# Six places in place of four for the raw expert weights of a two-layer decoder step

**Profile.** The page is one execution under the profiler, slowest core; times in us unless marked ns, Lnnn a source line. Parts: engine busy times, 40 slices in busy tenths (PEclk is TensorE's granted clock), DMA queues, the critical chain, the costliest instruction groups (busy, mean ns, idle before and its releaser), DMA issues.

```text
span 1623.2 us, 21739 instructions
## 1 busy us (share of the span) xinstructions
PE 1462.0 (90%) x8409; PEld 1184.2 (73%) x8409; DVE 1090.3 (67%) x1346; ACT 704.2 (43%) x648; POOL 245.7 (15%) x318
## 2 busy tenths in 40 slices
PE   7899999999599999998989987998895999999985
PEld 5787788867477777775479966797673777777762
DVE  3526671456598888894759996703556788888955
ACT  3423121422377777762132123213313677777740
POOL 1100120001112222221400012200011112221213
PEclk9999999999799999999989999999996999999998
DMA  9620174242589999997762101552624699999984
GB/s 333 230 71 1 33 258 186 101 160 104 201 317 352 348 350 355 347 343 280 239 196 79 52 1 41 185 185 85 250 100 177 238 344 341 357 349 366 355 318 166
DMA packets 107042, 356.74 MB, mean 220 GB/s; under 512 B 12441, under 2 KB 42169, under 8 KB 90049
## 3 DMA queue, kind: packets, MB, share of 16 engines
q1 hardware_dynamic: 87952, 312.89, 53.0%
q0 software_dynamic: 15456, 38.98, 6.7%
q10 hardware_dynamic: 3553, 3.73, 0.7%
HBM read 343.33 MB, written 28.72 MB: 229 GB/s over the span
## 4 chain that ended last, share of the span: by engine, by line
PE 47%; DVE 22%; DMA 15%; issue 8%; ACT 6%; POOL 1%; DVEq 0%; SPq 0%; ACTq 0%; POOLq 0%
PE ps L701 15%; DMA raw<-in_w_gate_dram 12%; PE ps L1149 8%; PE ps L730 7%; DVE wlo L2039 7%; PE ps L1290 3%; ACT whi L1600 3%; DVE xlo L1809 3%; PE ps L749 2%; DVE wlo L1806 2%; PE ps L1002 2%; PE ps L980 2%; DVE arena L2356 2%; PE ps L955 2%; DVE gb L2356 1%
## 5 line engine op out<-in xcount | busy, mean ns | idle before, releaser
L2039 DVE TENSOR_TENSOR wlo<-raw,whi 128x2048 fp32r<-128x2048 f32 x192 | 435.4, 2285 | 83.0 <-ACT whi L1600 82.8
L1600 ACT ACTIVATE whi<-raw 128x2048 fp32r<-128x2048 f32 x192 | 367.2, 1916 | 157.2 <-DMA raw<-in_w_down_dram 102.7
L1149 PE MATMUL ps<-whi,xhi 128*128 128x512 f32 x768 | 291.2, 406 | 33.8 <-issue 20.8
L1149 PE MATMUL ps<-wlo,xhi 128*128 128x512 f32 x768 | 284.7, 398 | 0.0
L1149 PE MATMUL ps<-whi,xlo 128*128 128x512 f32 x768 | 284.0, 397 | 0.0
L1149 PEld LDWEIGHTS ps<-whi,xhi 128*128 128x128 f32 x768 | 144.0, 191 | 72.0 <-issue 37.7
L1149 PEld LDWEIGHTS ps<-wlo,xhi 128*128 128x128 f32 x768 | 146.2, 190 | 34.6
L1149 PEld LDWEIGHTS ps<-whi,xlo 128*128 128x128 f32 x768 | 146.5, 191 | 32.7
L1806 DVE TENSOR_TENSOR wlo<-raw,whi 128x2048 fp32r<-128x2048 f32 x48 | 108.5, 2286 | 63.4 <-ACT whi L1424 63.3
L1809 DVE TENSOR_TENSOR xlo<-ps,xhi 128x1024 fp32r<-128x1024 f32 (+2 forms) x108 | 107.2, 994 | 61.6 <-ACT xhi L1429 24.6
L701 PE MATMUL ps<-whi,xhi 128*128 128x512 f32 (+1 forms) x400 | 130.4, 408 | 9.7 <-DVE wlo L1806 6.4
(11 more groups left out here) (349 smaller groups left out, 2047.4 us busy)
## 6 DMA issues: line engine op xcount, KB each, us to landing
raw<-in_w_gate_dram SPq DMA_DIRECT2D x66, 1024.0 KB, 8.7
raw<-in_w_up_dram SPq DMA_DIRECT2D x66, 1024.0 KB, 7.3
raw<-in_w_down_dram SPq DMA_DIRECT2D x64, 1024.0 KB, 7.1
raw<-in_w_k_dram SPq DMA_DIRECT2D x8, 1024.0 KB, 7.6
raw<-in_w_v_dram SPq DMA_DIRECT2D x8, 1024.0 KB, 10.4
raw<-in_w_q_dram SPq DMA_DIRECT2D x8, 1024.0 KB, 9.5
whi_rows<-in_cache_mem_k_dram SPq DMA_DIRECT2D x8, 1024.0 KB, 5.0
raw<-in_w_o_dram SPq DMA_DIRECT2D x8, 1024.0 KB, 6.7
```

The lines of the kernel that those rows point to most:

```text
L1149: mm = pe.matmul(ps[:, bank + half, :], x[:, k, :], w[s][:, at:at + 512], start=(k == 0 and n == 0), stop=(k == 2 * k_unit - 1 and n == 2))
L1600: act.activation(whi[s % RING][:, :], raw[r % RING][:, :], ACT.Copy).then_inc(sig("hi_made"), 1)
L2039: dve.tensor_tensor(wlo[s % RING][:, :], raw[r % RING][:, :], whi[s % RING][:, :].bitcast(F32), ALU.subtract).then_inc(sig("lo_made"), 1)
```

**Starting point.**

| what | value |
|---|---|
| median of 3 runs | 1625.68 us |
| the runs | 1624.60, 1625.68, 1627.41 us |
| span of the profiled execution (a time of its own is not recorded) | 1623.2 us |
| TensorE (PE) busy | 1462.0 us, 90% |
| VectorE (DVE) busy | 1090.3 us, 67% |
| ScalarE (ACT) busy | 704.2 us, 43% |
| mean DMA rate | 220 GB/s |

**Computes.**

```python
def hier_moe(x, w_group, b_group, w_router, b_router, w_gate, w_up, w_down):
    ...                                     # logits of 4 groups and of 16 experts
    top_v, top_i = lax.top_k(e_logits, TOP_K_INNER)        # 2 experts within the best group
    ...
    hg = jnp.einsum('md,edf->mef', xf, w_gate)             # w_gate: 16 x 1024 x 512
    hu = jnp.einsum('md,edf->mef', xf, w_up)               # w_up:   16 x 1024 x 512
    hid = jax.nn.silu(hg) * hu * gates.astype(x.dtype)[..., None]
    y = jnp.einsum('mef,efd->md', hid, w_down)             # w_down: 16 x 512 x 1024
```

**Modification.** The expert stages get two further raw places, at words 8448 and 6400 of the arena, so that the six units of one expert have a place each. The first four units of a stage take the ring's places as before; the fifth waits for the last tile of the attention's output product, the sixth for the router's transposes, and from the seventh on a unit waits for the low part of the unit six before it, in place of four. A small table (`passed`) that had lain in these words moves, in bfloat16. The places of the ring are released to what follows the stage by its units 91 to 94 in place of 93 to 96. Two groups of semaphores are merged, with offsets in their waits and no other effect.

```diff
     RING = 4
+    MOE_RING = RING + 2
...
+    def moe_slot(l, k):
+
+        k %= MOE_RING
+        return (MOE_RAW[l] + k) % RING if k < RING else k
...
-            ring_release += [("lo_made", MOE_SPL[u[1]] + j + 1) for j in range(6 * EXPERTS)]
+            last_in_ring = 6 * EXPERTS - MOE_RING
+            ring_release += [("lo_made", MOE_SPL[u[1]] + j + 1) for j in range(6 * EXPERTS - RING)]
+            ring_release += [("lo_made", MOE_SPL[u[1]] + last_in_ring + j + 1) for j in range(RING)]
...
-        passed = area(6400, FURTHER * EXPERTS, "p (j e) -> p j e", p=1, j=FURTHER)
+        passed = area(6100, FURTHER * EXPERTS // 2, p=1).bitcast(BF16).rearrange("p (j e) -> p j e", j=FURTHER)
+        moe_raw = [raw[i][:, :] for i in range(RING)] + [area(8448, UW), area(6400, UW)]
...
                 def expert_load(k, i, w, e):
 
-                    wait_release(sp, rb + k, 12 * i)
-                    slot = (rb + k) % RING
+                    slot = moe_slot(l, k)
+                    if k < RING:
+                        wait_release(sp, rb + k)
+                    elif k == RING:
+                        sp.wait_ge(sig(f"o{l}_mm"), past(f"o{l}_mm") + LASTT)
+                    elif k == RING + 1:
+                        sp.wait_ge(sig(f"lg{l}_tr"), past(f"lg{l}_tr") + 1)
+                    else:
+                        sp.wait_ge(sig("lo_made"), MOE_SPL[l] + k - MOE_RING + 1 + 12 * i)
...
-                    sp.dma_start(raw[slot][:, :].rearrange("p (k n) -> p k n", k=src.shape[1]), src).then_inc(sig(f"raw_landed{slot}"), 16)
+                    sp.dma_start(moe_raw[slot].rearrange("p (k n) -> p k n", k=src.shape[1]), src).then_inc(sig(f"raw_landed{slot}"), 16)
...
             def make_hi_moe(l, k, i):
 
-                r, s = MOE_RAW[l] + k, MOE_SPL[l] + k
-                act.wait_ge(sig(f"raw_landed{r % RING}"), LANDED[r] + 48 * i)
+                slot, s = moe_slot(l, k), MOE_SPL[l] + k
+                act.wait_ge(sig(f"raw_landed{slot}"), LANDED[MOE_RAW[l] + k] + 32 * i)
                 act.wait_ge(sig("split_used"), s - RING + 1 + 12 * i)
-                act.activation(whi[s % RING][:, :], raw[r % RING][:, :], ACT.Copy).then_inc(sig("hi_made"), 1)
+                act.activation(whi[s % RING][:, :], moe_raw[slot], ACT.Copy).then_inc(sig("hi_made"), 1)
...
             def make_lo_moe(l, k, i):
-                r, s = MOE_RAW[l] + k, MOE_SPL[l] + k
+                s = MOE_SPL[l] + k
                 dve.wait_ge(sig("hi_made"), s + 1 + 12 * i)
-                dve.tensor_tensor(wlo[s % RING][:, :], raw[r % RING][:, :], whi[s % RING][:, :].bitcast(F32), ALU.subtract).then_inc(sig("lo_made"), 1)
+                dve.tensor_tensor(wlo[s % RING][:, :], moe_raw[moe_slot(l, k)], whi[s % RING][:, :].bitcast(F32), ALU.subtract).then_inc(sig("lo_made"), 1)
```

More of the change, by code:

```diff
@@ L96, in trunk_kernel, with lands @@
     LANDED = []
-    landed_now = [0] * RING
-    def lands(pieces):
-        slot = len(LANDED) % RING
+    landed_now = [0] * MOE_RING
+    def lands(pieces, slot=None):
+        slot = len(LANDED) % RING if slot is None else slot
         landed_now[slot] += 16 * pieces
         LANDED.append(landed_now[slot])
+    def moe_slot(l, k):
+        k %= MOE_RING
+        return (MOE_RAW[l] + k) % RING if k < RING else k
     def plan(key, dst_split, src, wait_kv=False, pieces=1):
@@ L204, in trunk_kernel @@
         count["spl"] += 6 * EXPERTS
-        for _ in range(6 * EXPERTS):
-            lands(1)
+        for k in range(6 * EXPERTS):
+            lands(1, moe_slot(l, k))
     ring_release = []
@@ L247, in trunk_kernel @@
     share("kv_mm", [("kv_mm", MT), ("kv2_mm", MT)])
+    N_SMALL = {0: 5 + NB, 1: 7}
+    share("small_landed", [("small_landed0", 16 * N_SMALL[0]), ("small_landed1", 16 * N_SMALL[1])])
+    share("small_tr", [("ws_tr", 1), ("hist_tr", 1)])
     for event in ("mv", "rstd"):
@@ L531, in unit_value @@
             return base + k + 1 + 12 * i
-        N_SMALL = {0: 5 + NB, 1: 7}
         GB_LOADS = {}
@@ L808, in small_operands @@
             def small_operands():
-                pe.wait_ge(sig("small_landed0"), 16 * N_SMALL[0])
+                pe.wait_ge(sig("small_landed0"), past("small_landed0") + 16 * N_SMALL[0])
                 for g in range(G4):
@@ L1311, in conv_layer @@
             def conv_layer():
-                pe.wait_ge(sig("small_landed1"), 16 * N_SMALL[1])
+                pe.wait_ge(sig("small_landed1"), past("small_landed1") + 16 * N_SMALL[1])
                 pe.wait_ge(sig("moe0_lo"), past("moe0_lo") + TILES)
@@ L1478, in pooled_copy @@
                 if g == 0:
-                    act.wait_ge(sig("small_landed0"), 16 * N_SMALL[0])
+                    act.wait_ge(sig("small_landed0"), past("small_landed0") + 16 * N_SMALL[0])
                 act.wait_ge(sig("b_mm"), past("b_mm") + g + 1)
@@ L1842, in _ @@
                 make_lo(("wv0", q))
-            dve.wait_ge(sig("ws_tr"), 1)
+            dve.wait_ge(sig("ws_tr"), past("ws_tr") + 1)
             dve.tensor_copy(wsT, ps[:, 4, :].rearrange("p (g n) -> p g n", g=G4)).then_inc(sig("ws_copied"), 1)
-            dve.wait_ge(sig("hist_tr"), 1)
+            dve.wait_ge(sig("hist_tr"), past("hist_tr") + 1)
             for g in range(G4):
@@ L1884, in gate @@
                 if t == 0:
-                    dve.wait_ge(sig("small_landed0"), 16 * N_SMALL[0])
+                    dve.wait_ge(sig("small_landed0"), past("small_landed0") + 16 * N_SMALL[0])
                 m, bias = rows(t), b_rows if t < LASTT else b_rows_s
```

**Estimate beforehand.** In the expert stages, TensorE, the DMA engines and VectorE's split were taken to run near their limits at once. The sum 2 x (6.0 + 4 - 2.1 - 0.5) = 14.8 us faster gave 1611 us, range 1599 to 1624.

**Effect.** The kernel now needs 1.6% less time.

| | before | with the change |
|---|---|---|
| median | 1626.55 us (4 runs, 1624.60 to 1630.09) | 1600.21 us (4 runs, 1600.10 to 1600.44) |
| ratio | | 0.9839, 95% interval 0.9813 to 0.9866 |
| profiled execution: time, span | no time of its own, 1623.2 us | 1600.19 us, 1598.4 us |

What follows compares the result with a forecast made beforehand.

Steps and rivals of the forecast that it cites:

- head start: At each expert stage's start, two further units land in the DMA's idle time: 6.0 us less in the busy part per stage.
- The steady term: In each expert stage's steady part, deeper loads fill DMA gaps, busy share 0.94 to about 0.955 over 280 us: 4 us gained.
- a cap: In each expert stage, TensorE's idle time limits all gains together to about 17 us.
- The gather: At each expert stage's start, the first gather, queued behind five loads, takes 6.3 us and not 4.21: 2.1 us lost.
- meetings of the engines' limits: In each expert stage, a charge of 0.5 us for engines meeting their limits.
- The other side: TensorE's sequence and VectorE's order bind the steady part, earlier loads go unused, gathers come late: about 1630 us; slower, chance 0.08.

**Why the prediction was right in direction and too small.**

The main cause of the measured 26.3 us: in the steady part of each expert stage, the load of a unit waits for the split of the unit six before it, and no longer for that of the unit four before it. With four, a loop through the load (8.8 us for a gate unit), ScalarE (1.9 us) and VectorE's fixed order of work closed once in 19.6 us for each expert; TensorE needs 18.3 us. With the change but the distance put back to four, the kernel took 1625.0 us, beside 1625.9 for the kernel before; with only the steady distance of six and no head start (no two further units loaded in the idle time at a stage's start) it took 1596.3 us; with a distance of five, 1598.4 us.

- **What bounds the steady part.** The prediction named three resources near their limits at once, TensorE, the DMA engines and VectorE behind them. None of them alone set the pace of the kernel before, but the loop through them; with the change TensorE's own work does. The kernel before moved 353 GB/s there at a share of 0.95, and the changed kernel 378 GB/s: the DMA had room. With half the bytes in each load the old four places also gave 18.3 us for each expert, so the load counted by its time from release to landing. With the change, half the bytes left an expert at 18.3 us.
- **The steady term, 4 us per stage: this is the step that failed.** It took the DMA's share from 0.94 to about 0.955 over 280 us and the time in proportion (which gives 4.4 us). No row gave the 0.955. Measured: TensorE's idle time from 480 to 700 us went from 9.3 us to zero; the first expert stage became 16.0 us shorter, and the stretch from the second's first product to the end 13.9 us. Of the 16.0 us, 1.6 are not the loop's: in the kernel before, the last down product of the first stage took 7.35 us at a granted clock of 0.83, and with the change 5.78 us at 1.00. The row for 560 to 580 us had the size: 1.0 us idle in 20, 14 us over 280. The prediction used it for a cap, about 17 us for each stage, and not as the estimate.
- **The head start, 6.0 us per stage.** This step failed too. Two units did land early, but the gain is zero: with the head start alone the kernel took 1630.6 us, 4.7 us above the kernel before. The rates of the two traces fit with that: in the changed kernel (244 - 173) GB/s x 20 us = 1.4 MB more than before went from 420 to 440 us, 0.7 MB less from 440 to 460 us, and 0.5 MB less (305 against 331 GB/s) from 460 to 480 us. The loop, or with the change TensorE, set the pace, and not the bytes left to move.
- **The gather, 2.1 us per stage.** Measured: +2.62 us in the first layer (6.83 against 4.21) and +1.08 us in the second (5.26 against 4.18). The mechanism held, and its mean size is 1.9 us: without the head start the gathers took 4.27 and 4.34 us, and with it but half the bytes in each load 4.28 and 4.31 us. The prediction had five loads queued just ahead of the gather; four were issued from 417.3 to 418.6 us, and the next only at about 441 us. With three (distance five) the gathers took 4.25 and 4.32 us.
- **The sum.** 14.8 us were forecast and 26.3 measured. Two errors partly cancelled: 12 us for a head start that brings nothing, and 8 us for a steady part that brought 30 (16.0 + 13.9). Without the 12 us the same sum would have given 2.8 us. So it is partly luck that 1600.2 us lies within the stated range of 1599 to 1624 us, 1.2 us from its lower end. The 0.5 us per stage for meetings of the engines' limits came from no row, and no run measured it.
- **The other side,** that VectorE's order binds and the earlier loads are not used, was half of the truth: that order is in the loop, but the load's time is too, and with one further unit of distance TensorE no longer waited.

The Trainium skill, "Perfetto Trace Analysis", section "Optimization Strategy", says of a gap that keeps coming back on the engine that should be saturated that it can mean too few buffers for the next tile. This trace agrees: TensorE was idle for 1.0 us of 20 from 560 to 580 us and for 9.3 us of 220 from 480 to 700 us, and with one further unit of distance it was idle for none.

What stays open: the cause of the 2.9 us by which the changed kernel's trace is late before its first expert stage (the other traces, that of the old kernel with halved expert loads among them, are late by 0.4 to 2.4 us there); and whether the head start costs the 3.9 us between 1600.2 and 1596.3 us. The traces show 3.5 us of it as gathers (6.83 against 4.27 and 5.26 against 4.34 us) and, in the first layer, a granted clock of 0.91 from 460 to 480 us, where the run without the head start has 12 matmuls in 3.05 us and the changed kernel the same 12 in 4.50. The run without the head start has its own stretch at 0.91, from 440 to 460 us, ahead of those matmuls. A change that holds back the loads until the first gather has landed was not tried.

**What to carry to other kernels.**

Where several engines read 0.9 to 0.95 in a steady loop, look for the closed loop in the chain of waits (release, load, split, release) before taking any of them for saturated, and compare its period with the busiest engine's own work for one round. The difference, times the rounds, is the most that one more buffer can be worth, here (19.6 - 18.3) us x 16 experts x 2 layers = 42 us, and 30 us were measured. Not every round ran at 19.6 us: counted from one low part of the gathered rows to the next, the second stage's first two took 16.4 and 20.9 us before and 16.5 and 20.8 us with the change, and some of its later ones took 18.5 to 18.9 us before. Buffers that only brought loads forward into idle time, with the old distance behind them, were worth nothing here. Four loads issued just ahead of a small transfer that the next stage waits for delayed it by 1.1 to 2.6 us, so look at what lies ahead of such a transfer in the queues.

**What the runs showed of the hardware.**

- A DMA share of 0.95 was not a full DMA: 353 GB/s at that share, 378 and 379 GB/s at 0.99 to 1.00 over 220 us, and 403 GB/s over 20 us (460 to 480 us without the head start). The Trainium skill, "DMA: Bandwidth & Descriptors", section "Where 436 GB/s comes from", puts the HBM limit of a core at about 358 GB/s, half of its stack's 716, and has it bind transfers between HBM and SBUF. The traces here do not agree: with the kernel on one core only, the 378, 379 and 403 GB/s lie above it, and the measurement decides.
- A gather of 128 rows of 4 KB took 4.2 us at a stage's start in the kernel before, 5.2 to 6.8 us behind four early loads of 1 MB, 4.3 us behind four of 512 KB, and 8.2 us (median) in the full steady part, where TensorE did not wait for it.
- Where TensorE set the pace, the times spread less: over 0.3 us in four runs of the changed kernel, 2.8 us in four without the head start and 3.2 us in four with a distance of five. Where the loop did, they spread over 11.4 us (19 runs of the kernel before, 1621.6 to 1633.1 us), 18.1 us (7 others of it, 1619.1 to 1637.2 us), and 17.9 and 11.5 us (10 runs each with a distance of four and with the head start alone).
